# Whole-row weight loads for the embedding gate and the second layer's queries

## The edit

A weight load of 2 MB took 512 columns of all 1024 features: for each partition eight runs of 2048 bytes, features p, p+128, and so on. Now a load takes whole rows: partition p holds features 8p to 8p+7, and a load brings four of them for the gate (1024 columns) or two for the queries (2048 columns), one run of 16384 bytes for each partition. The transposes of x read every eighth feature to match. Both gate halves are now open over two loads, and all four query banks over four loads; the queries are moved out only after the last. So the scores come later, the choice begins at slot 11 of the query stage and not 5, the query stage has six more slots, and the plans of the two windows are dealt anew. The bytes and the number of matmuls stay.

```diff
-PQ_SLOTS = tuple(CHOOSE_FROM + USTEPS * n + 2 for n in EARLY)
+WIDE = 2
+WIDE_FROM = 11
+PQ_SLOTS = tuple((WIDE_FROM if r >= WIDE else CHOOSE_FROM) + USTEPS * n + 2 for r, n in enumerate(EARLY))
...
         (NEXT_SLOTS[0], 0, per_group("10101010102222222122222222222222"
-                                  "22211121101010111011111011112100")),
+                                  "22211121111111111111111111112110")),
         (NEXT_SLOTS[1], 0, per_group("22221121222122222211112222222221"
-                                  "11211010101110101011101010112100")),
+                                  "11211111111111111011111010112100")),
...
+        def dealt(w, k0, n):
+            return w.rearrange("(p k) n -> p k n", k=KC)[:, k0:k0 + n, :]
+
+        def wide_used(ins, rec):
+            wide_n[0] += 1
+            ins.then_inc(sem("wide_used"), 1)
+            slot_done(rec, sem("wide_used"), wide_n[0])
+
+        def dealt_transposes(name, tb, ready, n):
+            pe.wait_ge(ready, n)
+            x = xt[:, tb, :].rearrange("p (n k) -> p k n", k=KC)
+            for g in range(2):
+                nm = f"{name}_{tb}_{g}"
+                o = open_(nm)
+                for e in range(4):
+                    ins = nc.tensor.transpose(o[:, e * P:(e + 1) * P], x[:, 4 * g + e, :], ident[:, :])
+                close(ins, nm)
...
-            for half in range(2):
-                w, rec = take(rows(a["ple_w_gate"][l], half * 512, 512), KC, 512)
-                tok(f"pg{l}_{tb}_{half}", xT, w, cols(tb), 512, KC, ks=range(0, 4))
-                yield f"gate {half}a"
-                tok(f"pg{l}_{tb}_{half}", xT, w, cols(tb), 512, KC, ks=range(4, 8))
-                last_use(rec, f"pg{l}_{tb}_{half}")
-                yield f"gate {half}b"
+            for part in range(2):
+                w, rec = take(dealt(a["ple_w_gate"][l], 4 * part, 4), 4, D)
+                for half in range(2):
+                    nm = f"pg{l}_{tb}_{half}"
+                    o = bank(nm) if part else open_(nm)
+                    held.add(place[nm][0])
+                    for k in range(4):
+                        ins = mm(o[:, :], xT[:, 4 * part + k, cols(tb)], w[:, k, half * 512:half * 512 + 512],
+                                 part == 0 and k == 0, part == 1 and k == 3)
...
+        def pq_wide(l, tb, part, side):
+            if side == 0:
+                key_w["wide"] = take(dealt(a["peer_w_q"][l], 2 * part, 2), 2, 2 * D)
+            w, rec = key_w["wide"]
+            for c in range(8 * side, 8 * side + 8):
+                j, e = divmod(c, 4)
+                nm = f"pq{l}_{tb}_{j}"
+                o = bank(nm) if part or e else open_(nm)
+                held.add(place[nm][0])
+                for k in range(2):
+                    ins = mm(o[:, e * P:(e + 1) * P], w[:, k, c * P:(c + 1) * P], xT[:, 2 * part + k, cols(tb)],
+                             part == 0 and e == 0 and k == 0, part == 3 and k == 1 and e == 3)
...
                 if i < 8:
-                    pq_half(l, tb, i // 2, i % 2)
-                if i % 2 == 1 and 0 <= (i - 3) // 2 < 4:
-                    scores(l, tb, (i - 3) // 2)
+                    pq_wide(l, tb, i // 2, i % 2)
+                if 0 <= i - 8 < 4:
+                    scores(l, tb, i - 8)
...
-                if CHOOSE_FROM <= i < CHOOSE_FROM + USTEPS * early:
+                if WIDE_FROM <= i < WIDE_FROM + USTEPS * early:
                     while next(c) is None:
                         yield
```

More of the change, by code:

```diff
@@ L510, in tok @@
                 close(ins, name)
+        def dealt(w, k0, n):
+            return w.rearrange("(p k) n -> p k n", k=KC)[:, k0:k0 + n, :]
+        wide_n = [0]
+        def wide_used(ins, rec):
[11 more added lines that the diff above has]
+                close(ins, nm)
         def transposes(name, src, chunks, tb, ready, n):
@@ L752, in ple_slots @@
         def ple_slots(l, tb):
-            transposes(f"xP{l}", xt, KC, tb, x_ready[tb], l * X_LAYER + X_PEER)
+            dealt_transposes(f"xP{l}", tb, x_ready[tb], l * X_LAYER + X_PEER)
             yield "turn x"
@@ L761, in ple_slots @@
             await_T(f"xP{l}", tb)
-            for half in range(2):
-                w, rec = take(rows(a["ple_w_gate"][l], half * 512, 512), KC, 512)
-                tok(f"pg{l}_{tb}_{half}", xT, w, cols(tb), 512, KC, ks=range(0, 4))
-                yield f"gate {half}a"
-                tok(f"pg{l}_{tb}_{half}", xT, w, cols(tb), 512, KC, ks=range(4, 8))
-                last_use(rec, f"pg{l}_{tb}_{half}")
-                yield f"gate {half}b"
+            for part in range(2):
[7 more added lines that the diff above has]
+                                 part == 0 and k == 0, part == 1 and k == 3)
+                    if part == 1:
+                        close(ins, nm)
+                        held.discard(place[nm][0])
+                    if (part, half) == (0, 1):
+                        wide_used(ins, rec)
+                    elif half == 1:
+                        last_use(rec, nm)
+                    yield f"gate {part}{'ab'[half]}"
             yield "product"
@@ L912, in out_slots @@
             yield "apply"
+        def pq_wide(l, tb, part, side):
[10 more added lines that the diff above has]
+                             part == 0 and e == 0 and k == 0, part == 3 and k == 1 and e == 3)
+                if part == 3 and e == 3:
+                    close(ins, nm)
+                    held.discard(place[nm][0])
+            if side == 1 and part < 3:
+                wide_used(ins, rec)
+            elif side == 1:
+                last_use(rec, nm)
         def pq_slots(l, tb):
-            transposes(f"xT{l + 1}", xt, KC, tb, x_ready[tb], l * X_LAYER + X_MIX)
+            dealt_transposes(f"xT{l + 1}", tb, x_ready[tb], l * X_LAYER + X_MIX)
             yield "turn x"
@@ L920, in pq_slots @@
                 if i < 8:
-                    pq_half(l, tb, i // 2, i % 2)
-                if i % 2 == 1 and 0 <= (i - 3) // 2 < 4:
-                    scores(l, tb, (i - 3) // 2)
-                if i in (11, 12):
-                    spread(2 + 2 * tb, i - 11)
+                    pq_wide(l, tb, i // 2, i % 2)
+                if 0 <= i - 8 < 4:
+                    scores(l, tb, i - 8)
+                if i in (13, 14):
+                    spread(2 + 2 * tb, i - 13)
                 yield f"pq {i}"
@@ L1708, in ple_slots @@
             yield "gate 0b"
+            yield "gate 1a"
             gate(0)
-            yield "gate 1a"
             yield "gate 1b"
@@ L1785, in pq_slots @@
             for i in range(PQ_SLOTS[l * TB + tb]):
[L1786 to L1790, removed]
+                if i in (7, 8):
+                    for j in range(2 * (i - 7), 2 * (i - 7) + 2):
+                        queries(l, tb, j)
+                if 0 <= i - 9 < 4:
+                    scores(l, tb, i - 9)
+                if i in (14, 15):
                     act.wait_ge(x_ready[tb], X_LAYER + X_MIX)
-                    spread(2 + 2 * tb, i - 12)
-                m = (i - CHOOSE_FROM - USTEPS) // USTEPS
-                if (i - CHOOSE_FROM) % USTEPS == 0 and 0 <= m < EARLY[l * TB + tb]:
+                    spread(2 + 2 * tb, i - 14)
+                m = (i - WIDE_FROM - USTEPS) // USTEPS
+                if (i - WIDE_FROM) % USTEPS == 0 and 0 <= m < EARLY[l * TB + tb]:
                     gate_exp(n0 + m)
@@ L2355, in ple_slots @@
             yield "gate 1a"
+            yield "gate 1b"
             product(0)
-            yield "gate 1b"
             yield "product"
@@ L2468, in pq_slots @@
             for i in range(PQ_SLOTS[l * TB + tb]):
-                if CHOOSE_FROM <= i < CHOOSE_FROM + USTEPS * early:
+                if WIDE_FROM <= i < WIDE_FROM + USTEPS * early:
                     while next(c) is None:
                         yield
-                m = (i - CHOOSE_FROM - USTEPS - 1) // USTEPS
-                if (i - CHOOSE_FROM - 1) % USTEPS == 0 and 0 <= m < early:
+                m = (i - WIDE_FROM - USTEPS - 1) // USTEPS
+                if (i - WIDE_FROM - 1) % USTEPS == 0 and 0 <= m < early:
                     gates(n0 + m)
```

## The program it belongs to

```python
q = x @ peer_w_q[l]                  # (256,1024) @ (1024,2048): 8 heads, two halves of 128
s = q_half @ sub_keys[l].T           # 128 scores for each half of each head
# top 16 of each half, top 16 of their 256 sums, softmax: 16 experts for each head and token
y = sum(gate * gelu(x . u[e]) * v[e] for e in experts)      # 128 rows u|v for each token
x = layer_norm(ALPHA * x + y)
x = x + (p @ ple_w_proj[l]) * sigmoid(x @ ple_w_gate[l])    # w_gate is 1024 x 1024
```

## Baseline

| what | before |
|---|---|
| median of 3 runs | 2109.69 us (2107.52 to 2111.28) |
| span of the profiled execution | 2110.4 us |
| TensorE matmul busy | 1663.0 us (79%) |
| VectorE busy | 1212.2 us (57%) |
| ScalarE busy | 936.8 us (44%) |
| gathers (q0) | 544.55 MB, 63.1% of the span of the 16 DMA engines |
| other loads (q1) | 248.26 MB, 31.8% |
| chain that ended last | PE 46%, DMA 30%, DVE 13%, ACT 5% |

### Its profile

How to read it: one execution, slowest core, us unless ns; L and a number is a source line. 1 busy time by engine, 2 the same in 40 slices (tenths; PEclk the granted TensorE clock), 3 DMA queues, 4 the chain that set the end, 5 groups by cost and what they waited for, 6 DMA issues and landing times.

```text
span 2110.4 us, 27278 instructions
## 1 busy us (share of the span) xinstructions
PE 1663.0 (79%) x10706; PEld 1381.1 (65%) x10706; DVE 1212.2 (57%) x3076; ACT 936.8 (44%) x1352; POOL 662.2 (31%) x629
## 2 busy tenths in 40 slices
PE   7977678756679777568987765767996978999998
PEld 5446558656558577556867654557884977688694
DVE  2888866767885556974556688654444334152212
ACT  2115644546455634554564445555653343243000
POOL 4933424334433323343333334543222321000000
PEclk9997878857899987669998757989997989999999
DMA  9949999999999999999999999999999999875975
GB/s 361 360 159 410 398 365 397 416 415 416 419 393 414 413 409 412 412 405 416 412 414 413 405 410 406 408 403 408 405 413 397 421 412 401 276 280 216 341 242 199
DMA packets 190447, 795.19 MB, mean 377 GB/s; under 512 B 14152, under 2 KB 32192, under 8 KB 121712
## 3 DMA queue, kind: packets, MB, share of 16 engines
q0 software_dynamic: 76144, 544.55, 63.1%
q1 hardware_dynamic: 113600, 248.26, 31.8%
q10 hardware_dynamic: 576, 0.66, 0.1%
HBM read 792.37 MB, written 1.05 MB: 376 GB/s over the span
## 4 chain that ended last, share of the span: by engine, by line
PE 46%; DMA 30%; DVE 13%; ACT 5%; issue 2%; POOL 2%; SPq 1%; DVEq 0%; ACTq 0%; POOLq 0%
PE bank L409 34%; DMA arena<-in_uv,eidx 19%; PE bank L719 11%; DVE arena L2315 5%; DMA ring<-in_peer_w_q 4%; DMA ring<-in_w_in_2r 4%; ACT arena L1581 3%; POOL arena L1566 2%; DMA ring<-in_w_out 2%; ACT L1581 1%; DVE arena L2100 1%; SPq L1444 1%; DVE y_tok L2242 1%; DVE y_tok L2238 1%; ACT mid_region L1581 1%
## 5 line engine op out<-in xcount | busy, mean ns | idle before, releaser
L1566 POOL DMA_INDIRECT arena<-in_uv,eidx x512 | 563.0, 1100 | 1073.5 <-PE bank L719 946.5
L719 PE MATMUL bank<-ident,arena 128*128 128x128 f32 x4096 | 648.4, 323 | 309.2 <-ACT arena L1581 309.1
L2315 DVE CUSTOM_DVE_ANT_0 arena<-arena,x_tok 128x1024 f32<-128x1024 f32 x512 | 620.1, 1224 | 404.4 <-DMA arena<-in_uv,eidx 400.8
L719 PEld LDWEIGHTS bank<-ident,arena 128*128 128x128 f32 x4096 | 575.0, 169 | 380.5 <-ACT arena L1581 367.4
L1581 ACT ACTIVATE arena<-arena,coef 128x1024 f32<-128x1024 f32 x512 | 559.5, 1141 | 96.2 <-DVE coef L2326 95.9
L409 PE MATMUL bank<-xT,ring 128*128 128x128 f32 (+3 forms) x3872 | 463.2, 287 | 44.5 <-DMA ring<-in_peer_w_q 23.7
L409 PEld LDWEIGHTS bank<-xT,ring 128*128 128x128 f32 (+2 forms) x3872 | 445.0, 192 | 61.5 <-DMA ring<-in_peer_w_q 24.4
L1581 ACT ACTIVATE glu<-dots 128x2 f32<-128x2 f32 x256 | 51.9, 203 | 552.9 <-DVE dots L2315 551.2
L409 PE MATMUL bank<-ring,xT 128*128 128x512 f32 (+3 forms) x384 | 160.9, 573 | 15.9 <-DMA ring<-in_w_in_2r 13.0
L1581 ACT ACT_TABLE_LOAD x123 | 157.8, 1283 | 3.0 <-PEq L2921 0.8
L409 PE MATMUL bank<-ring,mid_region 128*128 128x512 f32 (+2 forms) x424 | 125.4, 459 | 17.0 <-DMA ring<-in_w_out 15.8
(11 more groups left out here) (293 smaller groups left out, 1166.1 us busy)
## 6 DMA issues: line engine op xcount, KB each, us to landing
ring<-in_w_in_2r SPq DMA_DIRECT2D x16, 2048.0 KB, 22.8
ring<-in_peer_w_q SPq DMA_DIRECT2D x14, 2048.0 KB, 31.7
ring<-in_w_ffn_down SPq DMA_DIRECT2D x10, 2048.0 KB, 8.6
arena<-in_w_ada SPq DMA_DIRECT2D x9, 2048.0 KB, 15.2
ring<-in_ple_w_gate SPq DMA_DIRECT2D x8, 2048.0 KB, 22.8
ring<-in_a_w_in SPq DMA_DIRECT2D x6, 2048.0 KB, 21.7
ring<-in_w_ffn_gate SPq DMA_DIRECT2D x8, 1408.0 KB, 11.3
ring<-in_w_ffn_up SPq DMA_DIRECT2D x8, 1408.0 KB, 11.2
```

What stands on the lines that cost most here:

```text
L719: ins = nc.tensor.matmul(bank(f"pe{l}_{tb}_{c // 4}")[:, (c % 4) * P:(c % 4 + 1) * P], gath[:, s, D + c * P:D + (c + 1) * P], ident[:, :], ...
L1566: pool.indirect_dma_start(gath[:, i % SLOTS, :], None, a["uv"], bass.IndirectOffsetOnAxis(ap=eidx[:, tb, i:i + 1], axis=0)).then_inc(sem(f ...
L2315: v.tensor_tensor_reduce(out=gath[:, s, 0:D], in0=gath[:, s, 0:D], in1=xt[:, tb, :], scale=1.0, scalar=0.0, op0=ALU.mult, op1=ALU.add, acc ...
```

## On the chip

Run time stayed within half a per cent, up by 0.44%.

| what | before | after |
|---|---|---|
| median, first measurement | 2110.02 us (4 runs) | 2121.20 us (4 runs) |
| ratio after to before, 95% interval | | 1.0044 [1.0029, 1.006] |
| the same kernels measured again later | 2111.32 us (18 runs) | 2116.99 us (10 runs), 1.0024 [1.0006, 1.0041] |
| span of the profiled execution | 2110.4 us | 2120.0 us |
| VectorE busy | 1212.2 us | 1211.0 us |

The change made the kernel slower, by some 6 to 11 us. No engine has more instructions than before, and only GpSimd is busier (673.2 us and not 662.2, for the same 629 instructions), so time was lost in waits. On the chain that ended last VectorE's share rose from 13 to 18%. The forecast was 2105 us, within 2094 to 2119.

What follows compares the result with a forecast made beforehand. The prediction took DMA traffic to bound the kernel where the change acts. Long runs save 6.6 us, less 2 us lost to VectorE's squeezed choice, giving about 2105 us, range 2094 to 2119.

Steps and rivals of the forecast that it cites:

- The kernel is bound by DMA where the change acts: From 780 to 940 us DMA share is 1.00 to 1.02 at 403 to 416 GB/s; time is bytes over rate.
- Fourteen loads in runs of 16384 bytes save 6.6 us: Second to fourth window: 29.4 MB of loads at the gathers' rate or better fall from 78.1 to 71.5 us.
- The loads land sooner, which is worth little: Loads should land sooner than the queries' 49.9 us after issue; they are prefetched, so worth little.
- VectorE falls short in the second window: Choice squeezed from about 24 groups to 19; these need about 112 us of VectorE, their gathers 97 us.
- The row buffers absorb most of it: Eight row buffers, worth about 20 us of DMA, should absorb most of VectorE's shortage; 2 us lost.
- The third window loses too: Choice squeezed from 27 groups to 22 there; in the slower case it drains the gathers' queue, costing 8 us.
- the strongest way to the other side: Choice drains the gathers' queue in both windows: 15 + 8 us against 6.6 saved, some 8 absorbed; 2118 us; slower 0.29.

## Looking back

### Why the prediction was wrong

The main cause of the outcome: the choice of the experts, begun six slots later, was squeezed into 19 groups of the second window, where VectorE then had more work than the gathers take time. The 37 dot products there and the four units of the choice need 106 us of VectorE, and the gathers of 37 rows 94 us. So VectorE set the pace: 32 gathers took 90.6 us and not 80.7. With the later choice and the new plans put into the kernel before, and nothing else (called the delay alone here), the kernel took 2120.6 us against 2110.35, the whole loss. With VectorE's dot products halved in addition, it took 2111.6 us, and the loss was gone. With the whole change, but the second window's slots dealt so that 47 rows came beside the choice again, it took 2111.8 us, and the loss was gone as well.

Point by point:

- **The kernel is bound by DMA where the change acts: right before the change, wrong after it.** The prediction read a DMA share of 1.00 to 1.02 from 780 to 940 us before and took the time as bytes over rate. After, the share fell to 0.97 and 0.87 in 860 to 940 us: the bound had moved to VectorE, at 93 to 97% from 820 to 900 us.
- **Fourteen loads in runs of 16384 bytes save 6.6 us: right in size, but only with VectorE out of the way.** With the dot products halved from group 36 of two windows on, the kernel with the delay took 2111.6 us in short runs and the whole change 2104.8 us, 6.8 us less. With full dot products the delay alone took 2120.6 us and the whole change 2121.2 and 2117.0 us in two measurements: the long runs are worth between nothing and 4 us there. In both prices the runs stand together with the order of matmuls and moves that came with them; the runs by themselves were not tried. The Trainium skill, DMA: Bandwidth & Descriptors, section Specifications, says that transfers of 512 bytes or more reach line rate; by that, runs of 2048 bytes would have left nothing to save. The 6.8 us speak against it here, as does the rate of all queues from 700 to 755 us, 413 GB/s before and 423 after, and the measurement decides.
- **The loads land sooner, which is worth little: right.** The queries' landing fell from 49.9 to 24.0 us, and the whole change with the second window's slots dealt anew was level with the kernel before, 2111.8 us, 0.9997 [0.9981, 1.0014].
- **VectorE falls short in the second window: right, and its size too.** The prediction reckoned 112 us of VectorE against 97 us of gathers for 19 groups. The trace has the choice at 59 us, a dot product at 1.27 us, and the stretch at 106 us against 94. The prediction left out that other loads pass in such a stretch too: 9.34 MB before, which gave VectorE its spare time, and 1.31 MB after.
- **The row buffers absorb most of it, "I count 2 us lost": this is the step that failed.** Of a shortage of 12 us, 9 with the other loads of the stretch, 9.9 us came through to the gathers, and the delay alone lost 89.0 - 80.7 = 8.3 us in the same place. Buffers worth about 20 us of DMA sound like a reserve for that. But a buffer whose row has landed and waits for VectorE cannot take the next gather, and not all eight were free to hold such rows: in the kernel before, a gather landed 12.4 us after its issue, and one was issued every 3.07 us (274 in 840 us), so by an estimate from these two numbers four buffers were on their way at any time. GpSimd waited up to 7.2 us for a buffer there, VectorE never for a row from 840 to 930 us, and the DMA rate fell to 328 GB/s. Nothing later makes up for it, since DMA sets the pace again: the kernel was 5.1 us behind at the head of the third window and 5.8 us at the last gather.
- **The third window loses too, as the strongest way to the other side had it: wrong.** There the same delay left 23 groups, 45 rows with 115 us of gathers against 116 us of VectorE. The kernel with the delay alone was 10.0 us behind before that window's rows and 8.5 us behind after them: no further loss.
- **The strongest way to the other side was the right one.** It named the choice that drains the queue of gathers and gave 2118 us. That it came so near to 2121.2 and 2117.0 us is partly luck, since its price erred in four terms that partly cancel: 15 us short in the second window where 9 to 12 were, 8 us absorbed where 4 at most were, 8 us short in the third window where nothing was lost, and 6.6 us saved where up to 4 were.

That the saving shrinks because VectorE, not the weights' queue, paced the end of the stretch is argued from the runs, not shown by one of them. At the gathers of group 52 of the second window the kernel after was 6.5 us ahead of the delay alone (852.4 against 858.9 us), at the last gather 3.0 us in one trace and 4.9 us in the other. Behind the last gather the first trace of the kernel after took 344.3 us to the end and the second 340.6 us, as in the kernel before; since the same kernel did both, these 3.7 us are not shown to be the change's.

### What to carry to other kernels

When work is moved within a stretch that one engine paces, add up what each engine must do in the shorter stretch and compare it with the bound there; a share averaged over a window (VectorE at 72% of 540 to 960 us) hides it. Buffers ahead of the new bottleneck absorbed little here, since by the estimate above half of them were still on their way, and most of the time that the transfers lost there stayed lost. A change in two parts, here longer runs and a later stage, is best priced part by part: the plan that put 47 rows beside the choice again, instead of 37, took the whole loss away.

### What was not expected of the hardware

Longer runs took a larger part of the DMA engines from the gathers while they lasted. From 690 to 720 us, with the queries' loads on their way, the weights' queue moved 4.87 MB in the kernel after, and 2.69 MB in the kernel before and with the delay alone. The gather of group 36 of the second window started at 753.8 us and not at 745.4, 8.4 us late; by group 40 it was 6.3 us early (778.7 against 785.0). The rows are late first and early afterwards, and the sum is what counts. From 540 to 1380 us the weights' queue needed 10786 fewer packets for the same bytes, nearly all of them the runs saved (12 loads with 128 runs and not 1024), and the queries' loads landed in half the time.

The Trainium skill, DMA: Bandwidth & Descriptors, section Queues, rings and completion order, says that a DMA engine takes turns between its queues packet by packet. By that, a queue with fewer, larger packets gets more bytes in each turn; the 4.87 MB against 2.69 and the fall of the landing from 49.9 to 24.0 us agree with it, though no trace here shows the turns themselves.
